# Root-mean-square norms applied after the product, and the product back fused with the feed-forward

## The diff under test

1. `project_back` and `ffn` become one block, `back_and_ffn`. x is added up as before, and as each tile of x is complete ScalarE makes the high part of gain times x and VectorE the low part (`Handover`), beside the squares and their sum. The feed-forward's first product takes these parts, which are not normalised.
2. The ones-matmul, Ln and Exp (`LateNorm`) stand between the first and the second product. The reciprocal root multiplies each product as it leaves its PSUM slot, so a hidden tile has VectorE make four multiplies (two out of PSUM, two of SBUF lines) where it made two; Sigmoid reads SBUF.
3. At the end of layer 0's feed-forward the same is done for the mixing norm of layer 1. The `rms_norm` block goes. The weights of the first two index products are loaded at the end of the feed-forward block; the spill of x and the first 32 key pages go to `index_products`, the other 32 to `index_scores_prompt`. The normalised parts, which the later products take, are made in `index_scores_sample` (`NormalisedParts`).
4. The semaphores are not recycled between feed-forward and layer 1, nor between the product back and the feed-forward of layer 1. Scratch tiles of the index blocks lie in the weights' raw buffer.
5. In `gla_prompt` the matmuls of the two partition halves alternate, and the transposes become matmuls with the identity.

```diff
+class Handover:
+    def start(self, dve):
+        dve.memset(self.sum, 0.0).then_inc(self.summed[0], 1)
+        dve.sem_inc(self.summed[1], 1)
+    def high(self, act, i, j, added):
+        u = 2 * i + j
+        act.wait_ge(added[0], added[1])
+        act.activation(self.h.hi[:, u, :], x, ACT.Copy, scale=self.gain[:, u:u + 1]).then_inc(self.hi_made, 1)
+        act.wait_ge(self.summed[j], i + 1)
+        act.activation(self.sq(j), x, ACT.Square).then_inc(self.squared[j], 1)
+    def low(self, dve, i, j):
+        dve.wait_ge(self.hi_made, u + 1)
+        dve.scalar_tensor_tensor(self.h.lo[:, u, :], self.S.xT[:, u, :], self.gain[:, u:u + 1], self.h.hi[:, u, :], ALU.mult, ALU.subtract).then_inc(self.made, 1)
+        dve.wait_ge(self.squared[j], i + 1)
+        dve.tensor_tensor(self.sum, self.sum, self.sq(j), ALU.add).then_inc(self.summed[j], 1)
+class LateNorm:
+    def tensor(self, pe, sums_made):
+        pe.wait_ge(sums_made[0], sums_made[1])
+        pe.matmul(self.new_ps, self.S.ones[:, :], self.sum[:, SEQ:T], start=True, stop=True).then_inc(self.summed, 1)
+        for at in (0, BANK):
+            last = pe.matmul(self.ps[:, at:at + BANK], self.S.ones[:, :], self.sum[:, at:at + BANK], start=True, stop=True)
+        last.then_inc(self.summed, 1)
+        pe.wait_ge(self.logged, 1)
+    def scalar(self, act):
+        act.wait_ge(self.summed, 1)
+        act.activation(self.rstd[:, SEQ:T], self.new_ps, ACT.Ln, ...).then_inc(self.logged, 1)
+        act.wait_ge(self.summed, 2)
+        act.activation(self.rstd[:, 0:SEQ], self.ps, ACT.Ln, ...).then_inc(self.logged, 1)
+        act.wait_ge(self.logged, 2)
+        act.activation(self.rstd, self.rstd, ACT.Exp, scale=-0.5).then_inc(self.ready, 1)
...
+def back_and_ffn(nc, S, layer, h, W, w_out, kt, operand, after=None):
+        def _(pe):
+            multiply_pairs(pe, S, W, kt, PAIRS, mixed, made=made_in_order(mixed_lo, 0))
+            before = PAIRS
+            multiply_one(pe, S, W, 0, before, h, made=made_in_order(to_ffn.made, 0))
+            pe.wait_ge(W.free[1], before + 1)
+            norm.tensor(pe, (to_ffn.summed[1], PAIRS + 1))
+            multiply_one(pe, S, W, 1, before, h)
...
+        def _(act):
+            def tile_of_hidden(i, before, first, next_kt):
+                W.high(act, 0, i + (before + 2), next_kt)
+                act.wait_ge(W.free[0], i + (before + 2))
+                act.activation(whole, gate, ACT.Sigmoid).then_inc(sigmoid_made, 1)
+                W.high(act, 1, i + (before + 2), next_kt)
+                act.wait_ge(whole_made, i + (first + 1))
+                act.activation(hidden.hi[...], whole, ACT.Copy).then_inc(hi_made, 1)
...
+        def _(dve):
+            def tile_of_hidden(i, before, first, next_kt):
+                W.low(dve, 0, i + (before + 2), next_kt)
+                dve.wait_ge(W.product[0], i + (before + 2))
+                dve.tensor_tensor(by3(gate), slot(S, 0), by3(norm.rstd), ALU.mult).then_inc(W.free[0], 1)
+                W.low(dve, 1, i + (before + 2), next_kt)
+                dve.wait_ge(sigmoid_made, i + (first + 1))
+                dve.tensor_tensor(gate, gate, whole, ALU.mult).then_inc(gated, 1)
+                dve.wait_ge(W.product[1], i + (before + 2))
+                dve.tensor_tensor(by3(whole), slot(S, 1), by3(norm.rstd), ALU.mult).then_inc(W.free[1], 1)
+                dve.tensor_tensor(whole, whole, gate, ALU.mult).then_inc(whole_made, 1)
+                dve.wait_ge(hi_made, i + (first + 1))
+                dve.tensor_tensor(hidden.lo[...], whole, hidden.hi[...], ALU.subtract).then_inc(lo_made, 1)
...
 def index_products(...):
         def _(sp):
-            for j in range(2):
-                W.load(sp, j, 1, KD, w[:, :, IQ + j * P:IQ + (j + 1) * P])
             sp.wait_ge(gap_zeroed, 1)
-            sp.dma_start(W.raw[:, :, 0, 0:KW], w[:, :, IK:IK + KW]).then_inc(W.loaded[0], 16)
-            sp.dma_start(W.raw[:, :, 0, LR_AT:M], w[:, :, CLR:CLR + GLA_RANK]).then_inc(W.loaded[0], 16)
-            pages.load(sp, range(N_SEQ // 2, N_SEQ))
+            sp.dma_start(W.raw[:, :, 0, 0:KW], w[:, :, IK:IK + KW]).then_inc(last_in, 16)
+            sp.dma_start(W.raw[:, :, 0, LR_AT:M], w[:, :, CLR:CLR + GLA_RANK]).then_inc(last_in, 16)
+            sp.dma_start(S.x_spill, S.xT).then_inc(spilled, 16)
+            pages.load(sp, range(0, 4))
             sp.wait_ge(turned, QT + 1)
@@
         def _(pe):
             for n, (j, m) in enumerate(((0, P), (1, P), (0, M))):
...
                 last.then_inc(W.product[j], 1)
+                if n == 0:
+                    norm.tensor(pe, (handed.summed[1], KD // 2 + 1))
@@
-            act.activation(by3(iqT[:, 0, :]), slot(S, 0), ACT.Copy).then_inc(W.free[0], 1)
+            dve.tensor_tensor(by3(iqT[:, 0, :]), slot(S, 0), by3(norm.rstd), ALU.mult).then_inc(W.free[0], 1)
@@ index_scores_prompt
             sp.dma_start(tri[:, :], S.c["tri"]).then_inc(loaded, 16)
+            pages.load(sp, range(4, N_SEQ))
@@ index_scores_sample, VectorE (scale: x times gain times the reciprocal root; low: line minus high part)
                 dve.tensor_copy(kT[:, n % 2, :, :], turn_ps[:, n % 2, :].rearrange("p (c s) -> p c s", c=4)).then_inc(copied, 1)
+                parts.scale(dve, n)
+                if n:
+                    parts.low(dve, n - 1)
+            parts.low(dve, KD - 1)
@@ index_scores_sample, ScalarE
             for g in range(2):
+                for k in range(4 * g, 4 * g + 4):
+                    parts.high(act, k)
                 act.wait_ge(dotted, 4 * g + 4)
@@ gla_prompt
-                for h in range(GLA_H):
-                    f, b = h // 2, h % 2
-                    half = slice(b * DH, b * DH + DH)
+                for f in range(2):
                     for s in range(NS):
-                        last = pe.matmul(a_ps[:, b, f, s * SUB:(s + 1) * SUB], ek[half, c % 2, f, s, :], ...)
+                        for b in range(2):
+                            half = slice(b * DH, b * DH + DH)
+                            last = pe.matmul(a_ps[:, b, f, s * SUB:(s + 1) * SUB], ek[half, c % 2, f, s, :], ...)
...
-                    last = pe.transpose(k_ps[:, f, :], ed[:, c % 2, f, :], S.ident[:, :])
+                    last = pe.matmul(k_ps[:, f, :], ed[:, c % 2, f, :], S.ident[:, :], start=True, stop=True)
```

More of the change, by code:

```diff
@@ L1461, in _ @@
         def _(sp):
-            before = 0
+            for j in range(2):
+                W.load(sp, j, 1, kt, back[:, 0:kt, j * P:(j + 1) * P])
+            sp.wait_ge(mixed_lo, kt)
+            sp.dma_start(S.xT, S.x_spill).then_inc(x_in, 16)
+            load_weight_pairs(sp, W, kt, PAIRS - 1, *w_pairs(w_out, 2 * P), before=1)
+            before = PAIRS
             for first, tiles in RUNS:
@@ L1520, in _ @@
                 before += tiles
-                last_run = (first, tiles) == RUNS[-1]
-                with act.Fori(0, PAIRS - 1) as i:
+                if (first, tiles) != RUNS[-1]:
+                    with act.Fori(0, PAIRS - 1) as i:
+                        for j in range(2):
+                            W.high(act, j, i + (before + 2), tiles)
                     for j in range(2):
-                        W.high(act, j, i + (before + 2), tiles)
-                        if last_run and squares:
-                            squares.square(act, i, j, (W.free[j], i + (before + 2)))
@@ L1527, in _ @@
-                if last_run and squares:
-                    for j in range(2):
-                        squares.square(act, PAIRS - 1, j, (W.free[j], before + PAIRS + 1))
+                        W.high(act, j, before + PAIRS + 1, KD)
+                else:
+                    for i in range(PAIRS):
+                        for j in range(2):
+                            if i + 1 < PAIRS:
+                                W.high(act, j, i + (before + 2), tiles)
+                            elif after and j == 0:
+                                W.high(act, j, i + (before + 2), KD)
+                            if after:
+                                to_next.high(act, i, j, (W.free[j], i + (before + 2)))
@@ new lines, in _ @@
+            dve.sem_inc(lo_made, 1)
+            for j in range(2):
+                dve.sem_inc(W.free[j], 1)
+                dve.sem_inc(W.lo_made[j], 1)
+            for k in range(kt):
+                dve.wait_ge(mixed_hi, k + 1)
+                dve.tensor_tensor(mixed.lo[:, k, :], operand(k), mixed.hi[:, k, :], ALU.subtract).then_inc(mixed_lo, 1)
+                if k < 2:
+                    W.low(dve, k, 1, kt)
+            to_ffn.start(dve)
+            dve.wait_ge(x_in, 16)
+            for i in range(PAIRS):
+                for j in range(2):
+                    add(i, j, 0)
+                    if i + 1 < PAIRS or j == 0:
+                        W.low(dve, j, i + 2, kt if i + 1 < PAIRS else KD)
+                    to_ffn.low(dve, i, j)
@@ L1578, in _ @@
+            W.low(dve, 1, PAIRS + 1, KD)
+            dve.wait_ge(norm.ready, 1)
```

(12 more changed lines are left out.)

357 lines of the change are left out of this document (154 added, 203 removed).

## The computation

```python
def rmsnorm(x, g):
    y = x * lax.rsqrt(jnp.mean(x * x, axis=-1, keepdims=True) + EPS)
    return y * g

for layer in range(2):
    h = rmsnorm(x, norm_mix[layer])
    x = x + mix(h)          # layer 0: h @ w_in_ab, convolution and window attention, @ w_out_ab
                            # layer 1: h @ w_in_cd, gated linear attention (GLA) and
                            #          indexer-chosen sparse attention, @ w_out_cd
    hf = rmsnorm(x, norm_ffn[layer])
    x = x + (silu(hf @ w_gate[layer]) * (hf @ w_up[layer])) @ w_down[layer]
```

## Where the time went without the edit

| What | Value |
|---|---|
| median of three timed runs | 3872.09 us |
| the profiled execution's own time | 3877.21 us |
| its span | 3875.1 us |
| mean granted TensorE clock | 0.87 of full speed |
| TensorE matmuls busy | 3190.8 us (82%) |
| VectorE, ScalarE, GpSimd busy | 1633.0, 896.0, 163.2 us |
| from the first down product's end to the index block, layer 1 (1801.8 to 1860.7) | 58.9 us, TensorE busy 3.4 |

### One profiled run, no edit

How to read it: one execution, slowest core, us unless ns; L and a number is a source line. 1 busy time by engine, 2 the same in 40 slices (tenths; PEclk the granted TensorE clock), 3 DMA queues, 4 the chain that set the end, 5 groups by cost and what they waited for, 6 DMA issues and landing times. The chain is left out here.

```text
span 3875.1 us, 47973 instructions
## 1 busy us (share of the span) xinstructions
PE 3190.8 (82%) x19536; PEld 2918.4 (75%) x19536; DVE 1633.0 (42%) x2336; ACT 896.0 (23%) x1373; POOL 163.2 (4%) x67
## 2 busy tenths in 40 slices
PE   3789877327799999996689855569997799999999
PEld 2789755216799999996579844455655799999998
DVE  2279533562422222224279959363323422122223
ACT  1225223101322111112211131224521232011110
POOL 0012100000100000000011100000000100000000
PEclk7899876656999999998789955689987899999999
DMA  5111138372111111111111000104064111111111
GB/s 176 38 39 44 43 108 269 125 187 75 37 43 45 48 43 44 49 40 65 37 39 49 22 7 13 33 26 134 7 214 143 33 43 49 44 43 43 49 41 69
DMA packets 304497, 257.12 MB, mean 66 GB/s; under 512 B 31313, under 2 KB 279218, under 8 KB 303322
## 3 DMA queue, kind: packets, MB, share of 16 engines
q1 hardware_dynamic: 298079, 223.42, 19.4%
q10 hardware_dynamic: 6300, 32.12, 2.5%
HBM read 226.72 MB, written 62.64 MB: 75 GB/s over the span
## 5 line engine op out<-in xcount | busy, mean ns | idle before, releaser
L364 PE MATMUL ps<-h_ffn,w_parts_ffn 128*128 128x352 f32 x6336 | 1036.5, 325 | 32.1 <-DVE h_ffn L1558 26.7
L364 PEld LDWEIGHTS ps<-h_ffn,w_parts_ffn 128*128 128x128 f32 x6336 | 1031.9, 189 | 37.4 <-issue 18.9
L364 PE MATMUL ps<-hidden_ffn,w_parts_ffn 128*128 128x352 f32 x3168 | 512.3, 323 | 0.0
L364 PEld LDWEIGHTS ps<-hidden_ffn,w_parts_ffn 128*128 128x128 f32 x3168 | 511.5, 188 | 0.0
L340 DVE TENSOR_TENSOR w_parts_ffn<-w_ffn,w_parts_ffn 128x1024 fp32r<-128x1024 f32 (+1 forms) x134 | 159.6, 1191 | 692.1 <-ACT w_parts_ffn L336 692.1
L336 ACT ACTIVATE w_parts_ffn<-w_ffn 128x1024 fp32r<-128x1024 f32 (+1 forms) x136 | 140.6, 1034 | 1008.0 <-PE ps L364 1007.8
L1553 DVE TENSOR_TENSOR home<-home,ps 128x1056 f32 (+1 forms) x48 | 60.2, 1254 | 369.2 <-PE ps L364 369.2
L364 PE MATMUL ps<-h,w_parts_cd 128*128 128x352 f32 x1152 | 188.6, 326 | 10.1 <-POOL w_parts_cd L340 10.1
L364 PEld LDWEIGHTS ps<-h,w_parts_cd 128*128 128x128 f32 x1152 | 188.3, 190 | 10.2 <-issue 10.2
L364 PE MATMUL ps<-operand_out,w_parts_out 128*128 128x352 f32 x1008 | 170.8, 332 | 22.1 <-DVE w_parts_out L340 22.1
L364 PEld LDWEIGHTS ps<-operand_out,w_parts_out 128*128 128x128 f32 x1008 | 169.8, 195 | 23.0 <-issue 23.0
(11 more groups left out here) (419 smaller groups left out, 3634.5 us busy)
## 6 DMA issues: line engine op xcount, KB each, us to landing
kv_early<-in_cache_dsa_kv SPq DMA_DIRECT2D x92, 256.0 KB, 3.1
w_ffn<-in_w_ffn_gate SPq DMA_DIRECT2D x44, 512.0 KB, 3.8
w_ffn<-in_w_ffn_up SPq DMA_DIRECT2D x44, 512.0 KB, 3.8
w_ffn<-in_w_ffn_down SPq DMA_DIRECT2D x32, 448.0 KB, 3.6
w_cd<-in_w_in_cd SPq DMA_DIRECT2D x20, 512.0 KB, 3.9
w_qk<-in_w_in_ab SPq DMA_DIRECT2D x18, 512.0 KB, 3.9
kv_late<-in_cache_dsa_kv SPq DMA_DIRECT2D x36, 256.0 KB, 3.1
x_spill<-home SPq DMA_DIRECT2D x2, 4224.0 KB, 14.8
```

The costliest lines, as they stand in the source:

```text
L364: last = pe.matmul(S.ps[:, j * 1536 + at:j * 1536 + at + size], w[:, k, j, :], x[:, k, t:t + size], start=k == 0 and n == 0, stop=k == kt ...
```

## Forecast, written ahead of the run

TensorE's queue was taken to bound the kernel, losing time at the norms. Terms -26.6 - 27.4 - 46.1 + 9.2 + 2.9 - 1.5 = -89.5 us, from a median of 3872.1, gave 3783; range 3770 to 3801 (some 85%).

## Measured

Run time went down by 2.3%.

| | before | after |
|---|---|---|
| median of the timed runs, four of each | 3870.26 us (3865.99 to 3874.41) | 3781.38 us (3779.81 to 3784.15) |
| ratio, after over before | | 0.977, 95% interval 0.9755 to 0.9783 |
| the profiled execution's own time, and its span | 3877.21, 3875.1 | 3779.81, 3778.0 |

The account below looks back on a forecast made before the run.

Parts of the forecast that it names:

- Borders 1 and 2: Product back to feed-forward in layers 0 and 1: TensorE no longer pauses at the norm, saving 26.6 and 27.4 us.
- The loop and the run borders: Feed-forward: VectorE's added multiplies are covered in the loop and at run ends, cost 0; other end 4 us.
- the cover of 0.3 us: Runs of 7 tiles: hidden tile's low part ready at 1728.9, needed by the product down at 1729.2.
- Border 3: Layer 0's feed-forward into layer 1's index products: 46.1 us saved, with SyncE's spill, table and page queue ending last.
- The bound for a table that comes at once: Border 3's upper bound: without the table's wait, TensorE's end at 1850.8 plus 4.9 sets the block, 51.5 us saved.
- The prompt's scores: Prompt's index scores: 32 pages in SyncE's queue lengthen the block from 27.52 to 36.7 us, cost 9.2.
- the sign: Prompt's scores: block about 37 us long with TensorE idle in its last 9.
- The sample's scores: Sample's index scores: lines and low parts behind the key copies delay the Relu by 3; cost 2.9 us, bounds 0 to 8.
- GLA: GLA's first chunk: alternating row halves save 1.5 us, bounds -3.0 to +0.7; later chunks, bound by VectorE, gain nothing.
- two readings of the trace, 0 and 3: GLA: row halves gain nothing by the sceptic's reading, or 3.0 us if they run in parallel as the skill page says.
- small costs add up: Rival, 18%: slower SyncE pages (5), cold sample stage (5) and run-border stalls (4) give 3797 us.
- The page queue is not last: Rival, 8%: the table comes early and TensorE ends the index block, 5.4 us more saved, GLA 1.5 more: 3776.

Follow-up runs that it names:

- the extra multiply: The changed kernel with one more VectorE multiply of 1024 elements, into unused PSUM, in each hidden tile's chain: 3792.32 us, 9.5 of the difference in layer 0's attention.
- the second column: Another profiled execution of the changed kernel, nothing edited, set against the profile of before; median of its four runs 3785.01 us, 0.9747 to 0.9781 over before.

## Afterwards

### Why the prediction was right

**Borders 1 and 2** held step by step: -26.8 and -27.6 against -26.6 and -27.4. The cover of the last parts came out as worked out (6.2 us), and the ones-matmuls cost 1.5, not the 2.0 taken: they never waited for the Ln of 32 columns. What each part of the change gives, the forecast did not say; the run with the norm first shows that the handover alone has half of it.

**The loop and the run borders.** No wait anywhere, as forecast, and the extra multiply confirmed the cover of 0.3 us that looked too thin to trust. The 1.1 us in each layer are of the forecast's size (0, other end 4) but not of its kind: the matmuls are slower, not late, and no row explains it.

**Border 3** was -45.5 against -46.1. It was right for its reason, the queue of SyncE with the table's 12 us behind the spill, and the run with the table first takes that reason away and gets 5.6 us back. The bound for a table that comes at once had left out that the pages then run beside the spill; the block ended at 48.6 and not at the 48.5 of TensorE's own end by more luck than working: TensorE had turned the last key at 1822.5, and SyncE was still the last (its tail of stores begins at 1822.91).

**The prompt's scores** took 36.7 us, to the tenth as summed from SyncE's queue. The queue was the right reason, the tenth was luck: the pages took 35.2 us and not 36.06, and 0.8 ahead of the first page was not in the sum. TensorE stood idle for the block's last 15.4 us and not the last 9 that I had named as the sign; I had left out that it was idle for the last 6 in before too.

**The sample's scores** are the term that was mis-sized, +4.8 where 2.9 was taken. The Relu moved by 3.2 where I had 3, but that is partly luck: 1.9 came from the lines and 1.3 from what I had left out, the most of it at the block's start, where two small loads behind 32 pages come 0.9 us later than VectorE wants them. Behind the Relu the sums ran at half clock, 1.65 more, which one of eight executions with these lines didn't show. The block was anywhere from 37.0 to 42.0 us with the same code, so a miss of 2 us in this term is less than it varies by. It is within the bounds (0 to 8).

**GLA** is the other, -2.7 where 1.5 was taken. I had two readings of the trace, 0 and 3, and split them; the matmuls do run side by side in row halves, except that the scores gain a fifth and not a half. The 3 would have been right in part by luck, as the 0.6 of the full-height matmuls was in neither reading.

**What was not in the sum:** 2.0 us of layer 1's product back. The pause ahead of its last 432 matmuls fell from 2.24 to 1.16 us, and these took 70.3 where they took 71.6:

```profile
2988.34 71.57 PE L364 MATMUL ps<-operand_out,w_parts_out 128*128 128x352 f32 x432 [2.24 <-DVE w_parts_out L340]
```

```profile
2919.23 70.31 PE L364 MATMUL ps<-hidden_ffn,w_parts_given 128*128 128x352 f32 x432 [1.16 <-DVE w_parts_given L340]
```

The 1.3 are the clock's: in before the granted clock was 0.50 behind the pause, and ten matmuls came 0.29 us apart or more instead of 0.16; in after it stayed at 1.00. The pause is shorter because the weight landed sooner: ScalarE could begin its high part 24.5 us into the stage in before and 23.7 in after. The stage took 98.7 to 99.0 us in three executions of before, one of them with the other placement, and 96.3 to 97.9 in nine of the ten with the change; the tenth, the run with GLA's old order, had a pause of 2.0 us, half clock behind it and 99.0 us again. What makes the weight land sooner wasn't tested. Four small stages won 3.3 us more in the second column, which no run tells from chance. With 1.2 more in GLA they outweigh the sample's 1.8 and the run borders' 2.3: the sum is 2.4 us short of the second column and 0.6 off the difference of the medians. The large terms were worked out; that the total came so near is luck, since misses of some 4 us on one side and over 6 on the other cancelled.

None of the rivals happened as a whole. Of "small costs add up" the sample's and the run borders' parts came true by 1.9 and 2.3 us, and SyncE's pages did not go slower. "The page queue is not last" is what the run with the table first made nearly true.

### What to carry to other kernels

When a full TensorE pauses only at norms, hand the next product unnormalised parts and multiply its output by the root: here waiting for the root held half of the 27 us, and the other half stayed won with the parts alone. Then look at the queue that is left last: a DMA queue waiting for a small load issued behind a large one, and 35 us of page loads put in a block that the other engines end in 27, still held 15 us (5.6 and 9.3) when the pauses were gone. Before a few microseconds are explained, compare the same stage over several executions: one stage here, with unchanged code, wandered by 10, another by 5 with its clock.

### What the runs showed of the hardware

- SyncE's wait for the same small table load was 11.1 us with a store of 4224 KB issued just ahead of it and 2.0 us when the load was issued ahead of that store; 32 page loads took 38.4 us beside the store and 34.9 behind it.
- Matmuls on alternating row halves of the array overlap: 4 of 64 rows by 128 columns in 0.73 us where 2 of one half took 0.72. The 32 scores (64x32 in the rows) gained less by alternating, 3.55 us against 4.48.
- In the sample's block the clock rose at different places in executions of nearly the same code: after a pause of TensorE of 10.3 us and of 19.7 us the first half ran at 0.77, after others of 10.2 and 19.6 us at 0.50. The length of the pause ahead does not decide it; what does stays open. The sums at that block's end ran at half clock in seven of eight executions with the same lines ahead of them and the same pause of 1.79 us, and at full clock in the eighth.
- In layer 1's product back the clock fell to half behind a pause of 1.9 to 2.2 us in four executions of four, and stayed full behind one of 1.3 us or less in nine of nine.
- Layer 0's attention ended anywhere from 912.5 to 922.3 us in thirteen executions.
